# Asking for three weight chunks of w_mix_out as the convolution's tap batches finish

**Profiler page.** The page is one execution under the profiler, slowest core; times in us unless marked ns, Lnnn a source line. Parts: engine busy times, 40 slices in busy tenths (PEclk is TensorE's granted clock), DMA queues, the critical chain, the costliest instruction groups (busy, mean ns, idle before and its releaser), DMA issues.

```text
span 1729.0 us, 14754 instructions
## 1 busy us (share of the span) xinstructions
PE 1289.3 (75%) x3852; PEld 639.0 (37%) x3852; DVE 1278.5 (74%) x2688; ACT 679.2 (39%) x1926; POOL 1043.9 (60%) x1031
## 2 busy tenths in 40 slices
PE   7999797867868678987777687988777755555555
PEld 3445445533423234643433233653433321111111
DVE  1912789796657779978756787979665998988776
ACT  2322348643322346853422244964323232122112
POOL 0000467776656666777665666777655677777773
PEclk9999999999988898989889788998899988888877
DMA  9376999999999999999999999999999999999996
GB/s 339 110 242 227 372 378 409 408 409 409 409 409 409 408 407 404 377 407 409 409 409 409 409 410 409 391 382 409 409 410 410 409 403 409 409 410 409 409 410 276
DMA packets 189652, 663.62 MB, mean 384 GB/s; under 512 B 22145, under 2 KB 29697, under 8 KB 189313
## 3 DMA queue, kind: packets, MB, share of 16 engines
q0 software_dynamic: 147456, 536.94, 78.3%
q1 hardware_dynamic: 41536, 123.91, 19.1%
q10 hardware_dynamic: 576, 1.84, 0.3%
HBM read 660.50 MB, written 2.10 MB: 383 GB/s over the span
## 4 chain that ended last, share of the span: by engine, by line
DMA 39%; PE 21%; POOL 13%; DVE 11%; issue 8%; ACT 8%; SPq 0%; DVEq 0%; ACTq 0%; POOLq 0%
DMA ring<-in_peer_v,idx 24%; DMA ring<-in_peer_u,idx 14%; POOL ring L709 13%; PE acc L1670 5%; DVE ring L1320 4%; PE g L1477 4%; ACT arena L845 2%; DVE y L1337 2%; PE g L1452 2%; PE g L1464 2%; PE acc L1464 1%; PE tp L1395 1%; ACT ta L803 1%; PE g L1457 1%; PE g L1635 1%
## 5 line engine op out<-in xcount | busy, mean ns | idle before, releaser
L1670 PE MATMUL acc<-ring,diag 128*128 128x512 f32 x1024 | 599.7, 716 | 349.3 <-DMA ring<-in_peer_v,idx 320.7
L709 POOL DMA_INDIRECT ring<-in_peer_u,idx x512 | 511.8, 1000 | 372.6 <-DVE idx L1286 188.7
L709 POOL DMA_INDIRECT ring<-in_peer_v,idx x512 | 531.6, 1038 | 291.3 <-PE acc L1670 127.9
L1320 DVE CUSTOM_DVE_ANT_0 ring<-ring,g 128x1024 f32<-128x1024 f32 x500 | 603.7, 1215 | 67.0 <-DMA ring<-in_peer_u,idx 63.6
L1670 PEld LDWEIGHTS acc<-ring,diag 128*128 128x128 f32 x1024 | 202.8, 216 | 657.0 <-issue 601.2
L1337 DVE SCALAR_TENSOR_TENSOR y<-ring,weight,y 128x1024 f32<-128x1024 f32 x196 | 251.5, 1283 | 177.7 <-DMA ring<-in_peer_v,idx 160.4
L949 ACT ACTIVATE gelu_a<-a_all 128x2 f32<-128x2 f32 x256 | 51.6, 201 | 640.6 <-DVE a_all L1320 639.7
L1477 PE MATMUL g<-wring,ta 128*128 128x512 f32 x608 | 287.1, 615 | 8.7 <-ACT ta L860 5.9
L1477 PEld LDWEIGHTS g<-wring,ta 128*128 128x128 f32 x608 | 120.4, 200 | 163.7 <-issue 148.5
L845 ACT ACTIVATE arena<-ident,conv_wT 128x128 f32<-128x128 f32 x372 | 116.7, 388 | 41.3 <-PE tp L1602 40.9
L952 ACT ACTIVATE weight<-gate,gelu_a 128x1 f32<-128x1 f32 x512 | 123.0, 287 | 8.4
(11 more groups left out here) (230 smaller groups left out, 1143.1 us busy)
## 6 DMA issues: line engine op xcount, KB each, us to landing
wring<-in_w_peer_query SPq DMA_DIRECT2D x56, 512.0 KB, 6.9
wring<-in_w_mix_out SPq DMA_DIRECT2D x32, 512.0 KB, 7.3
wring<-in_w_mem_q SPq DMA_DIRECT2D x32, 512.0 KB, 7.1
wring<-in_w_mem_out SPq DMA_DIRECT2D x32, 512.0 KB, 7.2
wring<-in_w_in SPq DMA_DIRECT2D x26, 512.0 KB, 7.9
wring<-in_w_mem_kv SPq DMA_DIRECT2D x16, 512.0 KB, 5.1
ring<-in_peer_u,idx POOLq DMA_INDIRECT x512, 12.7
ring<-in_peer_v,idx POOLq DMA_INDIRECT x512, 12.7
```

Of the source, the lines that this page charges most:

```text
L709: pool.indirect_dma_start(ring[:, number % RING, :], None, dram[table], bass.IndirectOffsetOnAxis(ap=idx[:, t % 2, s:s + 1], axis=0)) \
L1320: dve.tensor_tensor_reduce(out=ring[:, number % RING, :], in0=ring[:, number % RING, :], in1=row_of(t) if in_sbuf else g23, scale=1.0, sca ...
L1670: ins = pe.matmul(acc[:, b * 512:(b + 1) * 512], diag[:, n % DIAGS, :], ring[:, number % RING, b * 512:(b + 1) * 512], start=beat == 0, st ...
```

**Old kernel.**

- median of 3 runs: 1729.72 us (1725.85 to 1730.23)
- the profiled execution: its time, its span: 1730.79 us, 1729.0 us
- busy: PE, DVE, POOL, ACT: 75%, 74%, 60%, 39% of the span
- mean granted TensorE clock: 0.905
- moved by DMA: 663.62 MB, mean 384 GB/s
- by the gathers (software queue): 536.94 MB
- by SyncE's queue, weights mainly: 123.91 MB
- chain that ended last: DMA 39%, PE 21%, POOL 13%, DVE 11%

**Task.**

```
h = h + hybrid_mixer(rms_norm(h), ...)              # ends in concatenate([attn, u]) @ w_mix_out
h = h + memory_cross_attention(rms_norm(h), mem, ...)
h = h + peer_channel_mixer(rms_norm(h), ...)

# PEER, for a block of 128 tokens
u = peer_u[ib]                                      # (t, 8, 16, 1024)
a = gelu(einsum('thkd,td->thk', u, xb), approximate=False)
w = a * gb
v = peer_v[ib]
return einsum('thk,thkd->td', w, v)
```

**Modification.** The chunks 2, 3 and 4 of `w_mix_out` (the third to fifth of eight), for tiles 1 to 3, are asked for only once tap batches 3, 8 and 14 of the same tile (counted from 0) are done. SyncE issues in order, so chunks behind these are asked for later too, where they would have come earlier. Tile 0 stays as it was.

```diff
+ASKED_LATE = {("mix_out", 2): 3, ("mix_out", 3): 8, ("mix_out", 4): 14}
...
             def weights(n):
-                _, which, k = CHUNKS[n]
+                t, which, k = CHUNKS[n]
                 name, col, cols = WEIGHTS[which]
                 if n >= WRING:
                     sp.wait_ge(w_used, n - WRING + 1)
+                if t and (which, k) in ASKED_LATE:
+                    sp.wait_ge(taps_used, batch_number(t, ASKED_LATE[which, k]) + 1)
```

**Estimate beforehand.** The prediction took the kernel from about 260 us on to be bound by its DMA engines. Tiles 2 and 3 at -2 us each and tile 1 at +1 us summed to -3 us, giving 1726.5 us, range 1720 to 1733.

**Outcome.** New time over old: 1.0022, so close to no change.

The change makes the kernel slower by 0.22%: 1732.97 us against 1728.46 us for the kernel before, 15 runs each, ratio 1.0022 with a 95% interval of 1.0015 to 1.003, so 3.8 us more (2.6 to 5.2). The ratio compares all runs and is not the quotient of the two medians, which would be 1.0026 or 4.5 us, inside the same interval. The profiled execution has a span of 1732.5 us, with the same number of matmuls and gathers and the same 663.62 MB.

A forecast was written before the change was run, and what follows sets the result against it.

The forecast's parts named there:

- That tile 1 would lose: Tile 1: chunks leave 240 to 250 us (324 GB/s, TensorE full) for full slices after 270 us; up to 2.6 us, 1 likely.
- That the three chunks cost their full rate where they stood in tiles 2 and 3: Early chunks, shown for tile 3 from 1031.6 us: transfers full at 408 GB/s, so each 512 KB chunk costs 1.28 us.
- the route by which the prediction would have been slower: Every tile: early burst covered a gather stall; removing it idles transfers while late chunks delay expert rows; 1736 us, slower 0.10.
- That the taps of tiles 2 and 3 had room for chunks: Short slices at the taps of tiles 2 and 3 absorb up to 3.4 to 3.84 us each; about half taken, 2 us each.

**Why the prediction missed.**

The prediction took tiles 2 and 3 for a gain of 2 us each and tile 1 for a loss of 1 us, 1726.5 us in all. The kernel took 1732.97 us against 1728.46 us, 0.22% more: the wrong direction. That this time still lies inside the stated range of 1720 to 1733 us is owed to the width of the range. Two terms missed: tile 1 cost 4.0 us in place of 1, and tiles 2 and 3 gave 0.2 us in place of 4.

**The main cause is tile 1, and it is shown.** There the three chunks left a stretch bounded by TensorE (busy for 10.00 us of 10 from 230 to 250 us) and entered one bounded by transfers (405 to 410 GB/s from 270 to 320 us). With the late asking in tile 1 alone the kernel took 4.0 us more (ratio 1.0023, 1.0012 to 1.0034), the whole of the measured loss. The two halves of the move were measured apart: with the three chunks left out of tile 1 altogether it took the same time (1.0001, 0.9989 to 1.0012), so they had been free or nearly so; with them loaded once more at its taps, the convolution's batches, it took 2.9 us more (1.0007 to 1.0027 as a ratio), and 3 x 512 KB at 409 GB/s are 3.8 us. After the change the transfers run at 309 to 346 GB/s from 230 to 270 us, where they were at 385, 324, 381 and 411.

**That tile 1 would lose** was foreseen; its size was mis-sized. It was put at 1 us, at most 2.6 us for two chunks, since only the window from 240 to 250 us was read as one with time to spare. The third chunk was free too, though it went out at 223.5 us, where 409 GB/s were moved. All three are paid: a gather behind the taps of tile 1 landed at 343.0 us in place of 338.8, 4.2 us later, where one ahead of them had been 0.4 us later.

**That the three chunks cost their full rate where they stood in tiles 2 and 3** was right. Without them in those tiles the kernel took 8.0 us less (0.9954, 0.9938 to 0.9971), against 7.7 us for six chunks. So the route by which the prediction would have been slower, that the early burst of chunks covers a stall and its removal opens idle time, was not what happened: across the place of the burst in tile 2, the gathers' lateness against the kernel before fell from 4.2 to 0.4 us.

**That the taps of tiles 2 and 3 had room for chunks was the step that failed.** It was read from the GB/s: 329 and 331 of 409 between 1120 and 1140 us, 3.4 and 4.75 us of transfer that seemed free in tiles 2 and 3. With the chunks loaded a second time there the kernel took 7.8 us more (1.0045, 1.0029 to 1.0062), the full rate of six; with the late asking in tiles 2 and 3 alone it took the same time (0.9999, 0.9989 to 1.0009). The forecast of 4 us less for the two tiles lies outside that interval, which reaches to 1.9 us less.

**Where the room was lost.** The GB/s are a sum over 16 DMA engines, and a gather frees its consumer when its last part has landed. Each landing is told by sixteen increments of a semaphore, whose times are in the trace. In the kernel before, the sixteenth increments of one gather and the next came 1.28 us apart from 1080 to 1100 us, where the slices are full, and 1.21 to 1.27 us apart from 1120 to 1130 us, where only 329 GB/s were moved. What came further apart there were the first increments (1.44 us), and the time from a gather's first to its sixteenth shrank from 5.1 to 1.2 us. So the short slices were the parts that were ahead waiting while the last one caught up; for that last part there was no idle time to fill until about 1134 us. From 703 to 720 us, at the taps of tile 2 (362 GB/s from 700 to 710 us), the sixteenth increments were 1.25 to 1.29 us apart as well. After the change the last part did not catch up (5.8 us from first to sixteenth at 1130 to 1134 us). By the time at which a gather's bytes had been moved, the gathers near 733 and 1133 us were only 1.5 and 1.4 us later than before; they landed 5.4 and 5.3 us later. It comes due again: at 1000 to 1020 us the transfers run short (337 and 361 GB/s, where it had been 408 and 414) with as many gathers between issue and landing as before (9 at 1000 us, against 8).

The Trainium skill says in "DMA: Bandwidth & Descriptors", section "Why a DMA increments its semaphore by 16 and not by 1", that on the software path all 16 engines post their own increment, and that only the full 16 tell that all data has landed. The trace agrees in the count, 16 increments for each of the 1024 gathers of the kernel before, and the kernel waits for 16; by that statement the part that lags is one engine's share. The trace itself names the engine neither of a packet nor of an increment.

**Why TensorE did not show it at once.** At the taps of tile 3 TensorE was bounded by its own work, busy for 8 to 10 us of 10, and its matmuls near 1145 us started 0.8 us earlier than before, though gathers took 12.6 instead of 6.7 us from issue to landing. It had rows in hand: those matmuls used rows that had landed 12 us earlier in the kernel before (1133.8 us), and 6 us earlier in the kernel after (1139.1 us). Behind the taps, where it waits for rows again, it is 4.0 us late near 1267 us. Bytes added in a stretch bounded by an engine are paid at its end.

**What to carry to other kernels.**

Before moving a transfer, ask for both ends whether the rows behind it are waited for, and test each end by itself: leave the transfer out where it stands, and load it once more where it shall go. Here those pairs gave 0 and +2.9 us in one tile, -8.0 and +7.8 us in two others, and each sum was the effect of the move (+4.0 and -0.2 us) within its interval. A dip in the GB/s is no room as long as the last part of each transfer still comes at the full rate: read when the last parts land, and not how many bytes are moved. And look at each repetition of a stage apart: here the three chunks stood in a stretch bounded by TensorE in tile 1, and in one bounded by transfers in tiles 2 and 3.

**What the runs showed of the hardware that was not expected.**

The bytes of a gather can be moved on the whole 1 to 7 us before its last part lands (1.2 us near 733 us in the kernel before, 6.8 us near 998 us in the kernel after), and of its sixteen increments one can come alone behind the others: for that gather near 998 us fifteen came within 3.0 us and the sixteenth 5.0 us after them. The lead was large in stretches of full slices too, and it fell in some of them: in the kernel before, the time from the first to the sixteenth increment had a median of 10.0 us from 640 to 650 us and of 5.2 us from 650 to 660 us, at 408 and 411 GB/s. Across the dip at the taps it fell from 5 to 1.2 us. What sets the last part behind in the first place was not tried.
